# Host arrays laid out per partition and transfer, and a new order of the work around the mixing of a hybrid decoder layer

**Profile.** The page is one execution under the profiler, slowest core; times in us unless marked ns, Lnnn a source line. Parts: engine busy times, 40 slices in busy tenths (PEclk is TensorE's granted clock), DMA queues, the critical chain, the costliest instruction groups (busy, mean ns, idle before and its releaser), DMA issues.

```text
span 1030.8 us, 18016 instructions; the slowest of 8 cores (1016.3 to 1030.8 us)
## 1 busy us (share of the span) xinstructions
PE 948.1 (92%) x5810; PEld 487.8 (47%) x5810; DVE 673.3 (65%) x1090; ACT 319.9 (31%) x481; POOL 115.8 (11%) x191
## 2 busy tenths in 40 slices
PE   2599778899899999899999999999999999999995
PEld 0255445465455445544444444444443445775443
DVE  6888968781654657455864586854767864854576
ACT  4465666364522212233000332001331001542100
POOL 2005620000200120000200110200201100100002
PEclk9899899899999999899999999999999999999998
DMA  9929996116799995488364577244594334686302
GB/s 134 169 43 111 107 120 104 22 27 95 111 135 167 174 117 69 113 217 226 90 174 103 132 231 221 74 119 102 149 272 116 99 107 93 169 238 178 102 1 85
DMA packets 98912, 131.74 MB, mean 128 GB/s; under 512 B 7171, under 2 KB 88963, under 8 KB 98246
## 3 DMA queue, kind: packets, MB, share of 16 engines
q1 hardware_dynamic: 81190, 93.81, 33.4%
q0 software_dynamic: 17632, 36.78, 28.8%
HBM read 156.48 MB, written 27.64 MB: 179 GB/s over the span
## 4 chain that ended last, share of the span: by engine, by line
PE 77%; DMA 8%; DVE 8%; issue 3%; ACT 2%; POOL 1%; SPq 1%; DVEq 0%; POOLq 0%; ACTq 0%
PE psa L1536 52%; PE psb L1536 24%; DMA ring<-sc_w_up 4%; DMA Wu<-w_in 2%; DMA xJ<-xT 2%; DVE strm L620 1%; DVE lst L636 1%; PE psa L1875 1%; PE psb L1571 1%; ACT CAp L1288 1%; DVE psa L620 1%; DVE merged L620 1%; DVE vb L611 1%; DVE strm L611 1%; DVE mgt L620 0%
## 5 line engine op out<-in xcount | busy, mean ns | idle before, releaser
L1536 PE MATMUL psa<-x1T,ring 128*128 128x512 bf16 (+1 forms) x1280 | 232.2, 342 | 9.1 <-DMA ring<-sc_w_up 7.5
L1536 PE MATMUL psb<-ring,hid 128*128 128x512 bf16 x896 | 201.8, 379 | 0.0
L1536 PEld LDWEIGHTS psa<-x1T,ring 128*128 128x128 bf16 x1280 | 122.5, 99 | 118.4 <-issue 19.8
L611 DVE TENSOR_TENSOR hid<-rl 128x512 bf16<-128x512 f32 (+1 forms) x160 | 94.0, 588 | 93.5 <-ACT rl L1291 91.0
L1291 ACT ACTIVATE rl<-psa,cst 128x512 f32<-128x512 f32 (+1 forms) x160 | 96.8, 605 | 148.2 <-PE psa L1536 127.3
L1536 PEld LDWEIGHTS psb<-ring,hid 128*128 128x128 bf16 x896 | 86.5, 98 | 104.1 <-issue 2.8
L1291 ACT ACTIVATE pgt<-pgt 128x512 f32<-128x512 f32 (+1 forms) x34 | 21.4, 630 | 269.2 <-DVE pgt L611 269.2
L1291 ACT ACTIVATE sig<-psa,bhalf 128x512 f32<-128x512 f32 (+1 forms) x100 | 60.3, 606 | 136.2 <-PE psa L1536 124.2
L1536 PE MATMUL psa<-xJ,Wgb 128*128 128x512 bf16 (+1 forms) x320 | 64.1, 344 | 3.3 <-DVE vb L611 3.3
L1536 PE MATMUL psa<-xJ,Wga 128*128 128x512 bf16 (+1 forms) x320 | 62.4, 338 | 2.0 <-DVE yT L620 2.0
L620 DVE SCALAR_TENSOR_TENSOR mgt<-sig,psa 128x512 f32<-128x512 f32 (+1 forms) x60 | 35.1, 585 | 43.4 <-PE psa L1536 35.9
(11 more groups left out here) (206 smaller groups left out, 1200.1 us busy)
## 6 DMA issues: line engine op xcount, KB each, us to landing
ring<-sc_w_up SPq DMA_DIRECT2D x128, 256.0 KB, 5.8
ring<-sc_w_down SPq DMA_DIRECT2D x112, 256.0 KB, 4.9
sc_w_up<-w_up POOLq DMA_DIRECT2D x8, 1024.0 KB, 25.0
sc_w_down<-w_down POOLq DMA_DIRECT2D x16, 512.0 KB, 20.3
strm<-x_tok SPq DMA_DIRECT2D x16, 512.0 KB, 8.3
o_y<-strm SPq DMA_DIRECT2D x15, 512.0 KB, 7.1
wlast<-sc_w_down SPq DMA_DIRECT2D x16, 256.0 KB, 6.8
xJ<-xT POOLq DMA_DIRECT2D x3, 1024.0 KB, 20.6
```

The costliest lines, as they stand in the source:

```text
L611: did(v.tensor_tensor(out=out, in0=a, in1=b, op=op).then_inc(dve_done, 1))
L1536: return t.matmul(out, lhsT=lhsT, rhs=rhs, start=start, stop=stop, **kw)
```

**Old kernel.**

| what | before |
| --- | --- |
| runs | 1027.75, 1031.11, 1191.26 us |
| median | 1031.11 us |
| profiled execution: its own time | 1032.34 us |
| profiled execution: span of the slowest core | 1030.8 us |
| spans of the eight cores | 1016.3 to 1030.8 us |
| busy: TensorE, VectorE, ScalarE, GpSimd | 948.1, 673.3, 319.9, 115.8 us |
| mean granted TensorE clock, cores 0 to 3 and 4 to 7 | 0.979 and 0.975 |
| bytes moved, packets | 131.74 MB, 98912 |

**Reference program.**

```python
z = x @ w_in + b_in                                   # [ssm u | gMLP u, v | gate_a | gate_b]
u_a, z_b, gate_a, gate_b = jnp.split(z, ...)
y_a, hT_re, hT_im = s5_mixer(u_a, h0_re, h0_im, ...)  # complex diagonal SSM over positions, GELU, GLU
u_b, v_b = jnp.split(gelu(z_b), 2, axis=-1)
v_b = layer_norm(v_b, sgu_ln_g, sgu_ln_b)
y_b = u_b * spatial_mix(v_b, sgu_w, sgu_b)            # tril(W_s[h]) per chunk of 128, 4 heads
merged = sigmoid(gate_a) * (y_a @ w_branch_a) + sigmoid(gate_b) * (y_b @ w_branch_b)
x1 = layer_norm(alpha * x + merged @ w_out + b_out)
ff = square(relu(x1 @ w_up + b_up)) @ w_down + b_down
x2 = layer_norm(alpha * x1 + ff + sigmoid(x1 @ w_ple_gate + b) * (p @ w_ple))
```

**Modification.** The host stores the weights, xT and pT so that what one transfer brings to one partition is contiguous in device memory; `Wub` is laid out in two halves, one for each of its transfers. The scratch copies of w_up, w_down and w_pg keep that layout, and the transfers of the ring read rows of 1024 bf16 elements. In the order of the work: turns and chunk sums 8 to 11 come one turn later; the u groups 14 and 15 and `within(0)`, `within(1)` come before the mixing of head 0; the mixing of head 2 comes between the `ub` units of heads 2 and 3; the gate halves of the first two gates come before `within(4)` and `within(5)`, and the branch halves behind these; the last layer norm steps of VectorE are interleaved.

```diff
-TURN_AT = {..., 10: [7], 14: [8], 15: [9], 16: [10], 17: [11]}
-CHUNK_AT = {..., 12: [7], 15: [8], 16: [9], 17: [10], 18: [11]}
-WIDEN_AT = {3: (1, 0), 4: (1, 1), 12: (2, 0), 13: (2, 1)}
+TURN_AT = {..., 10: [7], 15: [8], 16: [9], 17: [10], 18: [11]}
+CHUNK_AT = {..., 12: [7], 16: [8], 17: [9], 18: [10], 19: [11]}
+WIDEN_AT = {3: (1, 0), 4: (1, 1), 13: (2, 0), 14: (2, 1)}
-G_WITHIN = {0: [6, 7], ...}
-G_Y = {1: [4, 5], 2: [6, 7], ...}
+G_WITHIN = {1: [6, 7], ...}
+G_Y = {2: [4, 5], 3: [6, 7], ...}
...
+def _rows(a):
+    k, n = a.shape
+    return np.ascontiguousarray(a.reshape(k // 128, 128, n).transpose(1, 0, 2).reshape(128, k // 128 * n))
...
+    sh["w_in"] = np.ascontiguousarray(np.concatenate([_rows(wi[:, c0:c0 + n]) for c0, n in W_IN], 1))
+    sh["w_up"] = ...reshape(4, 2, 128, 8, 512).transpose(3, 0, 2, 1, 4).reshape(4096, 1024)
+    sh["w_down"] = ...reshape(16, 2, 128, 2, 512).transpose(3, 0, 2, 1, 4).reshape(4096, 1024)
-        "xT": np.ascontiguousarray(xtok.T, f),
+        "xT": np.ascontiguousarray(np.concatenate([_rows(xtok[t0:t0 + n].T) for t0, n in BLOCKS], 1), f),
...
-    casts = [("w_up", 1024, 4096, 128), ("w_down", 4096, 1024, 256), ("w_pg", 1024, 1024, 512)]
+    casts = [("w_up", 4096, 1024, 512), ("w_down", 4096, 1024, 256), ("w_pg", 512, 2048, 256)]
...
-                    sp.dma_start(out=ring[n % NRING], in_=wsc[nm][k * 128:k * 128 + 256, c0:c0 + 512].rearrange("(a p) n -> p a n", p=128))...
+                    r0 = c0 // 512 * (512 if nm == "w_up" else 2048) + 64 * k
+                    sp.dma_start(out=ring[n % NRING], in_=wsc[nm][r0:r0 + 128, :].rearrange("p (a n) -> p a n", a=2))...
...
-                g.dma_start(out=out, in_=cols(nm, c0, out.shape[2])).then_inc(s, 16)
+                k, n = out.shape[1:3]
+                g.dma_start(out=out, in_=dr[nm][:, c0 * k:(c0 + n) * k].rearrange("p (k n) -> p k n", k=k)).then_inc(s, 16)
...
VectorE, tables and mixing:
             mix(1, 0)
             mix(1, 1)
+            join()
+            tick(s5b, 8)
+            mix(2, 0)
+            mix(2, 1)
+            join()
             v_sample()
-            join()
-            tick(s5b, 14 + 6 - 6)
-            mix(2, 0)
+            tick(s5b, 6)
+            mix(3, 0)
             mix_sample(2)
-            mix(2, 1)
-            mix(3, 0)
             mix(3, 1)
...
VectorE, the last layer norms:
             for c in range(3):
                 down_out(3, 1, c)
                 ln2_moments(3, c)
-                for _ in ln2_norm(3, c):
-                    pass
+                late = ln2_norm(3, c)
+                next(late)
+                if c < 2:
+                    next(late)
...
-            for _ in ln2_norm(3, 3):
-                pass
+            last = ln2_norm(3, 3)
+            next(last)
+            next(late)
+            next(last)
...
TensorE:
-            mix(0, 0)
-            t.wait_ge(act_done, at("act", "v", 15))
+            t.wait_ge(act_done, at("act", "us"))
             u_in(14)
-            t.wait_ge(act_done, at("act", "v", 16))
+            t.wait_ge(act_done, at("act", "u", 13))
             u_in(15)
             within(0)
             within(1)
             t.wait_ge(act_done, at("act", "u", 15))
+            mix(0, 0)
             mix(0, 1)
...
-            t.wait_ge(dve_done, at("dve", "mix", 1, 1))
             t.wait_ge(ld_wub2, 16)
             for u in range(5):
-                if u >= 2:
+                if u < 2:
+                    t.wait_ge(dve_done, at("dve", "mix", 1, u))
+                else:
                     t.wait_ge(act_done, at("act", "ub", 2, u - 2))
                 u_gate(2, u)
...
+            mix(2, 0)
+            mix(2, 1)
+            chunk_in(12)
+            lt_turn(14)
+            chunk_in(13)
             for u in range(5):
...
                 u_gate(3, u)
-                if u in (1, 3):
-                    chunk_in(12 + u // 2)
-                    lt_turn(14 + u // 2)
-            mix(2, 0)
-            mix(2, 1)
+                if u == 1:
+                    lt_turn(15)
+            mix(3, 0)
+            mix(3, 1)
             chunk_in(14)
-            mix(3, 0)
             chunk_in(15)
-            within(4)
-            within(5)
-            mix(3, 1)
...
             t.wait_ge(dve_done, at("dve", "mix", 3, 0))
+            gate_in(0, 0, 0, True)
+            gate_in(1, 0, 1, True)
+            within(4)
+            within(5)
             t.wait_ge(ld_wpb, 16)
             for i in range(5 * NEARLY):
-                gate(i, i // 5, i % 5, True)
+                if i < 2:
+                    gate_out(i, 0, i, True)
+                else:
+                    gate(i, i // 5, i % 5, True)
```

More of the change, by code:

```diff
@@ L30 @@
 BANK_T = [7, 4] * 4 + [7, 4, 5, 6] * 2
-U_BANK = [0, 1] * 7 + [3, 2]
-TURN_AT = {0: [0], 1: [1], 2: [2], 3: [3], 7: [4], 8: [5], 9: [6], 10: [7], 14: [8], 15: [9], 16: [10], 17: [11]}
-CHUNK_AT = {1: [0], 2: [1], 3: [2], 4: [3], 9: [4], 10: [5], 11: [6], 12: [7], 15: [8], 16: [9], 17: [10], 18: [11]}
-WIDEN_AT = {3: (1, 0), 4: (1, 1), 12: (2, 0), 13: (2, 1)}
-G_WITHIN = {0: [6, 7], 5: [8, 9, 10, 11], 10: [12, 13, 14, 15]}
-G_Y = {1: [4, 5], 2: [6, 7], 7: [8, 9], 8: [10, 11], 11: [12, 13], 12: [14, 15]}
-G_SAMPLE = {2: 1, 8: 2, 13: 3}
+TURN_AT = {0: [0], 1: [1], 2: [2], 3: [3], 7: [4], 8: [5], 9: [6], 10: [7], 15: [8], 16: [9], 17: [10], 18: [11]}
+CHUNK_AT = {1: [0], 2: [1], 3: [2], 4: [3], 9: [4], 10: [5], 11: [6], 12: [7], 16: [8], 17: [9], 18: [10], 19: [11]}
+WIDEN_AT = {3: (1, 0), 4: (1, 1), 13: (2, 0), 14: (2, 1)}
+G_WITHIN = {1: [6, 7], 5: [8, 9, 10, 11], 10: [12, 13, 14, 15]}
+G_Y = {2: [4, 5], 3: [6, 7], 7: [8, 9], 8: [10, 11], 11: [12, 13], 12: [14, 15]}
+G_SAMPLE = {3: 1, 8: 2, 13: 3}
 G_WIDEN = {3: 2, 8: 3}
@@ L60 @@
 CSTW = sum(n for _, n in CST)
+W_IN = [(0, 512), (512, 256), (768, 256)] + [(c0, 512) for c0 in range(1024, 3584, 512)]
+def _rows(a):
+    k, n = a.shape
+    return np.ascontiguousarray(a.reshape(k // 128, 128, n).transpose(1, 0, 2).reshape(128, k // 128 * n))
 def _host_layout(inp):
@@ L65, in _host_layout @@
     sh = {}
-    for nm, k in (("w_in", "w_in"), ("w_glu", "w_glu"), ("w_pa", "w_branch_a"), ("w_pb", "w_branch_b"), ("w_out", "w_out"),
-                  ("w_up", "w_up"), ("w_down", "w_down"), ("w_ple", "w_ple"), ("w_pg", "w_ple_gate")):
-        sh[nm] = np.ascontiguousarray(inp[k][0])
+    for nm, k in (("w_glu", "w_glu"), ("w_pa", "w_branch_a"), ("w_pb", "w_branch_b"), ("w_out", "w_out"), ("w_ple", "w_ple")):
+        sh[nm] = _rows(inp[k][0])
+    wi = inp["w_in"][0]
+    sh["w_in"] = np.ascontiguousarray(np.concatenate([_rows(wi[:, c0:c0 + n]) for c0, n in W_IN], 1))
+    sh["w_up"] = np.ascontiguousarray(inp["w_up"][0].reshape(4, 2, 128, 8, 512).transpose(3, 0, 2, 1, 4).reshape(4096, 1024))
+    sh["w_down"] = np.ascontiguousarray(inp["w_down"][0].reshape(16, 2, 128, 2, 512).transpose(3, 0, 2, 1, 4).reshape(4096, 1024))
+    sh["w_pg"] = np.ascontiguousarray(inp["w_ple_gate"][0].reshape(4, 2, 128, 1024).transpose(0, 2, 1, 3).reshape(512, 2048))
     def bc(a, p=128):
@@ L118, in _core_layout @@
         "x_tok": np.ascontiguousarray(xtok, f),
-        "xT": np.ascontiguousarray(xtok.T, f),
-        "pT": np.ascontiguousarray(ptok.T, f),
+        "xT": np.ascontiguousarray(np.concatenate([_rows(xtok[t0:t0 + n].T) for t0, n in BLOCKS], 1), f),
+        "pT": np.ascontiguousarray(np.concatenate([_rows(ptok[t0:t0 + n].T) for t0, n in BLOCKS], 1), f),
         "h0": np.ascontiguousarray(np.concatenate([oh(inp["state_ssm_re"][0, sl]), oh(inp["state_ssm_im"][0, sl])], 1), f),
@@ L257, in build @@
     ub = [sb(f"ub{i}", DO + 8256 * i, [128, TT]) for i in range(2)]
-    Wub = sb("Wub", DO + 16512, [128, 8, 512], BF16)
+    Wub = sb("Wub", DO + 16512, [128, 2, 8, 256], BF16)
     LTc = sb("LTc", DO + 24768, [128, 2, 4, 16, 16], BF16)
@@ L422, in load_group @@
                         sp.wait_ge(pe_done, at("pe", "group", OWNER[n - NRING]))
-                    sp.dma_start(out=ring[n % NRING], in_=wsc[nm][k * 128:k * 128 + 256, c0:c0 + 512].rearrange("(a p) n -> p a n", p=128)).then_inc(ring_full[n % NRING], 16)
+                    r0 = c0 // 512 * (512 if nm == "w_up" else 2048) + 64 * k
+                    sp.dma_start(out=ring[n % NRING], in_=wsc[nm][r0:r0 + 128, :].rearrange("p (a n) -> p a n", a=2)).then_inc(ring_full[n % NRING], 16)
                     if last is not None:
                         kk = 8 * last + 2 * i
-                        sp.dma_start(out=wlast[:, kk:kk + 2, :], in_=wsc["w_down"][128 * kk:128 * kk + 256, 512:1024].rearrange("(a p) n -> p a n", p=128)).then_inc(ld_last[last], 16)
+                        r0 = 2048 + 64 * kk
+                        sp.dma_start(out=wlast[:, kk:kk + 2, :], in_=wsc["w_down"][r0:r0 + 128, :].rearrange("p (a n) -> p a n", a=2)).then_inc(ld_last[last], 16)
                 gi += 1
@@ L435, in load_pg @@
                     sp.wait_ge(cast_pg, 32)
```

(66 more changed lines are left out.)

**Effect.** Faster: a run takes 1.3% less time than it did.

The kernel after took 1015.73, 1016.56, 1016.91 and 1061.71 us; before took a fourth time of 1056.89 us beside the three given above. In some executions (here 1061.71 us after, 1056.89 and 1191.26 us before) the cores of one die show a lower granted clock, and every ratio in this document leaves those out. The ratio of after to before is 0.9873, 95% interval [0.9833, 0.9914]: 1.3% or some 13 us faster, within 2%.

A forecast was written before the change was run, and what follows sets the result against it. The prediction took TensorE, busy 92% of the span, as the bound and summed 4 (start) + 3 (ring) + 10 (mixing waits) + 2 (clock) + 1 (tail) = 20 us, so 1031 becomes 1011 us, range 999 to 1023.

The forecast's parts named there:

- the waits around the mixing: Between 100 and 190 us TensorE waits 19.7 us for vb, LTp and vg; the new order fills them, taking off 10 us.
- TensorE bounds the kernel: Over the whole span TensorE is busy 92%, so gains come only where it stands still or runs at a lower clock.
- The start: Until Wu is in, at 49 us, longer contiguous runs make the loads 8% faster: 4 us.
- A speed-up of a quarter: Case where long runs speed the loads by a quarter: the start gives some 10 us, time near 1003 us.
- The ring: TensorE's ring waits cost 7.5 us; their packets double from 1 KB to 2 KB, which gains 3 us.
- 2 us by the clock: Between 100 and 190 us TensorE's clock falls to 0.83 and 0.77 in two stretches; recovering it gives perhaps 2 us.
- The way to the other side: Strongest case for not faster: VectorE's tables absorb the earlier start, moved turns only shift waits; 5 to 8 us remain.
- The tail: At the end a 1.28 us scale step moves behind the last aggregation, filling a 0.97 us wait for GpSimd: 1 us.

**Why the time fell by 1.3% and the forecast of 20 us was too large.**

The main cause of the measured outcome is the layout, and within it the feed-forward's transfers, after which no core waits long for its ring of weight buffers: with the whole layout alone the kernel had a ratio of 0.9922 (8 us), with that of w_up, w_down and w_pg alone 0.9946 (5.6 us). The new order alone had 0.9955 (4.6 us). Both together had 0.9873, 13 us. The forecast of 20 us failed on one term above all, the waits around the mixing.

- *TensorE bounds the kernel, so gains lie in its waits and in its clock.* Right for where to look: its share stayed at 92 to 93%. But it was then used as a price list, which is where the sum went wrong.
- *The start: 8% off the 49 us until the weights of the u groups are in, 4 us.* Right in kind, a little high in size. On the median core the v tiles start 2.6 us earlier with the layout alone, and the GLU still 2.6 us earlier. The argument was right too: rows of 2 KB weren't short enough to cost much. The blocks of xT landed in 19.1 us in place of 21.3 us (medians of the eight cores), 10% less. That this is near the 8% is luck: the 8% came from one core, where a load in 2 KB rows took 12.1 us and one in 4 KB rows 11.2 us, and over the eight cores the same two took 10.6 and 10.7 us. A speed-up of a quarter didn't come. (The forecast's 1003 us for that case is a slip: with 10 us at the start its own terms give 1005 us.)
- *The ring: 3 us.* Too small. The layout of the three feed-forward weights alone gave 5.6 us. The time is that of the slowest core, and the slowest cores were slow in good part because of these waits: 7.4 and 7.5 us on cores 6 and 7, and 0.7 us on core 1. With the layout alone they were 0 to 1.8 us on every core. On core 7 the stretch from the GLU to TensorE's last matmul took 756.9 us where the median core took 748.3 us, and with the layout alone 746.6 us. Of these some 10 us TensorE stood idle for 7.5 us less and was busy for 2.8 us less, at a granted clock of 0.991 in place of 0.989, so the waits cost some clock besides themselves. For the slowest core's time a wait that differs from core to core is worth about its largest value, not a share of it. The usual transfer didn't get faster: for w_up the median over the cores was 4.7 us to landing before and 4.8 us after, but three cores were at 5.3 to 5.8 us before, and none above 5.0 us after.
- *TensorE's waits around the mixing, between 100 and 190 us: 10 of 19.7 us come off, and 2 us by the clock.* The 10 us of waits are the step that failed. With the order alone the time from the first v tile to the GLU fell from 199.3 to 195.0 us in the median of the cores: 4.3 us in place of 12. TensorE's idle time in it fell by 1.4 us only (24.5 to 23.1), in place of 10; the other 2.9 us are the same matmuls run at a higher granted clock (0.945 to 0.965 over the stretch), where 2 were forecast. The forecast named the work there a chain and yet priced TensorE's waits as holes, half of which other TensorE work can fill. They are links of the chain: mixing matmuls, two steps of VectorE per half (1.29 and 1.23 us), the next ub units, their activation. Work moved into one hole left another later: the wait for the table `LTp` from ScalarE grew from 5.2 to 6.3 us, and waits of 2.3 and 1.3 us for ScalarE's `uS` and `LT` came in. What did shrink is VectorE's own waiting for the mixing matmuls, 7.3 us before and 2.7 us after on the cores shown; that it is the source of the 4.3 us fits in size and wasn't tested. That the mixing is a chain was tested from both sides. With VectorE's first step on each half left out, 10.3 us of work in the chain, the first gate came 5.5 us earlier and the kernel took 1011.4 us. With four table steps left out, 5.1 us of work beside the chain, it came 0.8 us earlier, the time didn't change measurably, and VectorE stood idle for 4.08 us.
- *The way to the other side: VectorE's tables absorb the earlier start, the moved turns only shift waits, some 1024 us.* Half of it held. Putting the turns of tables back to their old places in the kernel after gave 1016.65 us, the same time. The start wasn't absorbed: its 2.6 us were still there at the GLU.
- *The tail, where a scale step fills a wait for GpSimd: 1 us.* Right: from TensorE's last matmul to the end 10.1 us became 9.1 us in the median of the cores, and 8.9 us with the order alone, while with the layout alone it stayed at 10.2 us.

Put together: 2.6 (start) + 5.6 (ring) + 4.3 (order) + 1.0 (tail) = 13.5 us, against 4 + 3 + 12 + 1 = 20 us forecast, and some 13 us measured. 1016.7 us lies in the range of 999 to 1023 us, but in part by luck: the ring was 2.6 us too small and the start and the order 1.4 and 7.7 us too large, so that errors of both signs met. Some of these terms are medians of the cores and others ratios of the slowest core's time, so they need not add up exactly; the order and the tail have 5.3 us here, and the order alone gained 4.6 us in the kernel's time.

What stays open: why the ring transfers of cores 6 and 7 in particular were late before, and how much of the layout's gain there comes from the longer reads and how much from the casts that write the scratch copies. Neither was tried. The casts of w_up landed in 24.9 us before and 25.1 us after in the median of the cores, and all ring waits are for w_up, which speaks for the reads but doesn't show it. Nor did a run separate the clock from the waits around the mixing: whether the higher clock follows from where the waits lie is read from the traces alone.

**What to carry to other kernels.**

Before counting an engine's waits as room for other work, follow the releaser one step on: if the engine that releases it is itself waiting for the first one in the same stretch, the two form a chain. Here the gain of the reordering, 4.3 us, was of the size of the second engine's waits (7.3 us, of which 2.7 us stayed) and not of the first one's (19.7 us). On several cores, look at a wait on every core, since the metric pays for the largest one. Longer runs in transfers whose packets are at 1 KB already saved 3% of the packets' time on one queue here and nothing that shows on the other, which counts only where something waits for them. Before reading such a gain from two pages, see whether they show the same core: here one core against another would have given 5% on both queues.

**What the runs showed of the hardware.**

- The clock gave more than the waits did. With the new order alone TensorE's idle time from the first v tile to the GLU fell by 1.4 us, and its busy time by the other 2.9 us, at a granted clock of 0.965 in place of 0.945. From 134 to 192 us the clock was 0.90 in the median of the cores before, 0.86 with the new layout alone, and 0.94 with the new order alone and with both. Between 134 and 196 us on core 7 before, TensorE ran at half clock (1.2 of its 2.4 GHz) from about the end of each of four waits of 2.5 to 3.4 us, 17.1 us in all; on core 1 after, from the end of two waits of 2.3 and 3.2 us, 6.8 us in all; in between it ran at full clock. Cores differ: after, they had 0.94 to 1.00 from 134 to 192 us, and with the four table steps left out also 0.94 to 1.00 (median 0.97), here core 1:

```profile
134.00:192.00 58.00, 47.98 (x452) 27.65 (x452) 41.36 (x50) 36.97 (x53) 5.67 (x14) 1.00 0.72 102
```

  The Trainium skill ("TensorE: Matmul & The Clock Gate", HAM oscillation — how this bites in real kernels) describes how TensorE is throttled again when short bursts of matmuls alternate with waits, in its example with waits for DMA. The trace agrees in direction, with waits for VectorE and ScalarE: the stretches below full clock lie behind the longest waits. The matmuls behind the 6.3 us wait for `LTp` on core 1 after took 3.62 us for eight, where others of the same form took 1.90 us.
- A casting load from rows of 16 KB was some 10% faster than one from rows of 2 KB while the queues were full: xT's blocks of 1024 KB landed in 20.5 to 22.3 us on the eight cores before (median 21.3) and in 18.8 to 20.0 us after (19.1). Later, with less beside it, `Wout` fell from 37.8 to 44.4 us to 25.9 to 33.3 us, and nobody waited for it.
- The time of packets went with their bytes: on the hardware queue a packet of 1024 B took 54 to 63 ns before and one of 2048 B 104 to 118 ns after, by core. Per byte, the cores of one execution differed more than the medians of the two layouts did (twice 55 ns against 111 ns).
